# Layer 2 of a four-layer backbone: the pooling mixer done half by half beside the MLPs

## The diff under test

For layer 2, each half is pooled, projected and normed on its own: half 1 beside the up and down products of layer 1's half 0, half 0 beside those of layer 2's half 1. The first 8 columns of half 1 need the last 8 of half 0; they are computed alone for all channels at once by a chain of small operations between the two MLPs (`border_chain`, `border_up`). Meanwhile PE does columns 512 to 1,023 of the first 8 up units, and columns 0 to 511 of them after. Norm 4 now takes its statistics from sums over the chunks made by VectorE, then one fp32 product (as norms 1, 3 and 5 did) and not from bf16 products for each chunk. The statistics of a summed norm that follow a down product are issued after the first up unit, not before it. The modulation tiles are regrouped: up to four a down unit, none beside layer 1's half 0.

```diff
-            for _i, _s in enumerate(_slots):
-                MOD_AT.setdefault((_l, *_ph, _s), []).append((_n, _b[_i % len(_b)]))
-                _n += 1
-        assert _n == 48, _n
+    MODS = {}
+
...
+    mods_at(MOD_PHASES[1], tiles(1, 14, 48), sorted([k for k in range(1, 26)] + [k for k in range(1, 26, 3)]), (0, 1, 2))
+    mods_at(MOD_PHASES[2], tiles(2, 0, 28), [k // 4 for k in range(28)], (0, 3, 4))
+    mods_at(MOD_PHASES[3], tiles(2, 28, 48) + tiles(3, 0, 10),
+            sorted([k for k in range(1, 26)] + [3, 8, 13, 18, 23]), (0, 1, 2))
+    mods_at(MOD_PHASES[4], tiles(3, 10, 38), [k // 4 for k in range(28)], (0, 3, 4))
+    mods_at(MOD_PHASES[5], tiles(3, 38, 40), (4, 5), (0,))
+    mods_at(MOD_PHASES[6], tiles(3, 40, 48), range(8), (0, 1, 2))
+
+    POOL_DVE, POOL_ACT = {0: {}, 1: {}}, {0: {}, 1: {}}
+    for _h, _base in ((1, 10), (0, 13)):
+        for _k in range(24):
+            _s = _base + _k if _base + _k < NJ else NJ + (_base + _k - NJ) // 3
+            POOL_DVE[_h].setdefault(_s, []).append(_k)
+            if _k % 3 == 0:
+                POOL_ACT[_h].setdefault(_s, []).append(_k // 3)
 
     REST_PE = {('out', 1): 0, ('up', 1): 1, **{('up', 4 * (c - 1)): c for c in range(2, C)}}
     REST_ACT = {('out', 1): 2, ('out', 2): 2, ('up', 0): 1, ('up', 1): 2, ('up', 2): 2, ('up', 3): 1}
...
                     unit(('up', l, h, j), w8(g, jj), h_cols(h), (relu, (l, h, j)), h_need(2 * l, h))
-                    flush()
+                    if j or not pending or pending[0][0] not in SUMMED:
+                        flush()
                 give(g, ('up', l, h, q * 4 + 3))
...
+        def pool_units(h):
+            def units(at):
+                if at == 33:
+                    pool_w[0] = take('pool')
+                if at in (33, 34):
+                    R = RING[slot[pool_w[0]]]
+                    for mo in range(4 * (at - 33), 4 * (at - 32)):
+                        gr, mi = mo // 2, mo % 2
+                        ks = (gr * 2, gr * 2 + 1)
+                        unit(('out', 2, h, mo), [R[:, k * 256 + mi * P:k * 256 + (mi + 1) * P] for k in ks],
+                             [y_of(2, k, h) for k in ks], (z, (4, h, mo)), [yrec.at((2, k, h)) for k in ks])
+                if at == 34 and h == 0:
+                    give(pool_w[0], ('out', 2, 0, 7))
+                if at == 36:
+                    stats_of_sums(4, h)
+            return units
+
+        def half_unit(g, j, b, key, drain):
+            narrow[0] = 1
+            p = pair()
+            claim(p, drain)
+            bank[key] = p
+            ws = w8(g, j % 4)
+            for kc in range(C):
+                e.wait_ge(*h_mod.at((4, 1, kc)))
+                ins = e.matmul(PS[p][:, b], lhsT=ws[kc], rhs=H[1][kc][:, b], start=(kc == 0), stop=(kc == 7))
+            ins.then_inc(*mm.up(key))
+
+        def border_up():
+            gs = [take('k8', 'mlp_w1', 2)]
+            for j in range(8):
+                if j == 2:
+                    flush()
+                if j == 4:
+                    gs.append(take('k8', 'mlp_w1', 2))
+                half_unit(gs[j // 4], j, slice(512, 1024), ('half', j), (relu, ('half', j)))
+            narrow[0] = 1
+            p = pair()
+            claim(p, (bdv, 'z'))
+            bank['border out'] = p
+            R = RING[slot[pool_w[0]]]
+            e.wait_ge(*bdv.at('d'))
+            for mo in range(C):
+                for i in range(2):
+                    k = mo // 2 * 2 + i
+                    ins = e.matmul(PS[p][:, mo * 8:mo * 8 + 8], lhsT=R[:, k * 256 + mo % 2 * P:k * 256 + (mo % 2 + 1) * P],
+                                   rhs=DB[:, k * 8:k * 8 + 8], start=(i == 0), stop=(i == 1))
+            ins.then_inc(*mm.up('border out'))
+            give(pool_w[0], 'border out')
+            narrow[0] = 1
+            p = pair()
+            claim(p, (bdv, 'var2'))
+            bank['border stats'] = p
+            e.wait_ge(*bdv.at('zq'))
+            for lo, src in ((0, ZBN), (512, ZSN)):
+                for kc in range(C):
+                    ins = e.matmul(PS[p][:, lo:lo + 8], lhsT=ONESM, rhs=src[:, kc * 8:kc * 8 + 8], start=(kc == 0), stop=(kc == 7))
+            ins.then_inc(*mm.up('border stats'))
+            e.wait_ge(*bdv.at('h'))
+            for j in range(8):
+                half_unit(gs[j // 4], j, slice(0, 512), ('up', 2, 1, j), (relu, (2, 1, j)))
+                if j % 4 == 3:
+                    give(gs[j // 4], ('up', 2, 1, j))
+            for q in range(2, 8):
+                g = take('k8', 'mlp_w1', 2)
+                for jj in range(4):
+                    j = q * 4 + jj
+                    unit(('up', 2, 1, j), w8(g, jj), h_cols(1), (relu, (2, 1, j)), h_need(4, 1))
+                give(g, ('up', 2, 1, q * 4 + 3))
 
...
-                sconv(l)
-            elif l == 3:
-                gb = take('bd')
-                gm = take('k8', 'lru_w_in')
-                narrow[0] = 1
-                mini_rec(1, gm, flush)
-                give(gm, ('mini', 1))
-                lru_both(2, gb, lambda: mini_blocks(gb), lambda g: mini_rec(0, g))
-            out_proj(l)
-            mlp(l)
+        layer0()
+        sconv(1)
+        out_proj(1)
...
+        def pool_steps(h, at, after):
+            for c in POOL_ACT[h].get(at, ()):
+                pool_in(h, c)
+            if at in (34, 35):
+                for mo in range(4 * (at - 34), 4 * (at - 33)):
+                    squares(4, h, mo)
+            steps(after, {36: 1, 38: 5, 39: 7}.get(at, 0))
+
...
+        def layers_1_and_2(side):
+            sconv(1, side)
+            norms = out_proj(1, None)
+            up(1, 1, norms[0], norms[1])
             run_out(norms[0])
             run_out(norms[1])
             for mo in range(C):
-                squares(2 * l + 1, 1, mo)
-            lnB = norm(2 * l + 1, 1)
-            if l == 2:
-                return with_tail(lnB)
-            up(l, 0, None, lnB)
+                squares(3, 1, mo)
+            lnB, outB, outA = norm(3, 1), norm(4, 1), norm(4, 0)
+            for j in range(NJ):
+                pool_steps(1, j, outB)
+                e.wait_ge(*mm.at(('up', 1, 0, j)))
+                e.activation(out=HID[j], in_=PS[bank['up', 1, 0, j]], func=AF.Relu,
+                             bias=V('b1', 32 + j)).then_inc(*relu.up((1, 0, j)))
+                steps(lnB, 1 if j == 1 else 2 if 6 <= j <= 9 else 0)
             for mo in range(C):
-                squares(2 * l + 1, 0, mo)
-                steps(lnB, 2)
-            run_out(lnB)
-            return norm(2 * l + 1, 0)
...
+            if ln in SUMMED and ln % 2 and mo > 1:
+                sum_squares(ln, h, mo - 1)
             e.wait_ge(*mm.at(key))
...
-                if mo > 1:
-                    sum_squares(ln, h, mo - 1)
                 if mo == 7:
                     sum_squares(ln, h, 7)
 
...
+        def pool_part(h, k):
+            c, part = k // 3, k % 3
+            gr = c // 2
+            w, off = POOL_WINDOWS[gr], (0, 1, 3, 7)[gr]
+            hp = HP_AT[h][c]
...
+                    e.memset(hp3[:, 3:4, 264:272], 0.0).then_inc(*pooled.up((h, c, 'pads')))
+                    e.wait_ge(*pooled.at((h, c, 'pads')))
+                e.wait_ge(*hpool.at((h, c)))
+                if h == 0:
+                    e.tensor_scalar(out=hp3[:, 3, 264:272], in0=HPX[:, c, 8:16], scalar1=m_ap, scalar2=None, op0=ALU.mult)
+                e.tensor_scalar(out=hp3[:, 1:4, 0:8], in0=hp3[:, 0:3, 256:264], scalar1=m_ap, scalar2=None, op0=ALU.mult)
+                e.tensor_scalar(out=hp3[:, 0:3, 264:272], in0=hp3[:, 1:4, 8:16], scalar1=m_ap, scalar2=None,
+                                op0=ALU.mult).then_inc(*pooled.up((h, c, 'edge')))
+                e.wait_ge(*pooled.at((h, c, 'edge')))
+                e.scalar_tensor_tensor(out=pa(1, NF, 0), in0=hp[:, 0:NF - 1], scalar=V('side', 0), in1=hp[:, 1:NF],
+                                       op0=ALU.mult, op1=ALU.add).then_inc(*pooled.up((h, c, 'left')))
+                e.wait_ge(*pooled.at((h, c, 'left')))
+                e.scalar_tensor_tensor(out=pa(1, NF - 1, 0), in0=hp[:, 2:NF], scalar=V('side', 1), in1=pa(1, NF - 1, 0),
+                                       op0=ALU.mult, op1=ALU.add).then_inc(*pooled.up((h, c, 2)))
+            elif part == 1:
+                lvl, o, vlo, vhi = 2, 0, 1, NF - 1
+                while lvl < w:
+                    hs = lvl // 2
+                    vlo, vhi = vlo + hs, vhi - hs
+                    e.wait_ge(*pooled.at((h, c, lvl)))
...
+                                          in1=M.unsqueeze(1).broadcast_to([P, n, hw]), op=ALU.mult)
+                ins.then_inc(*pooled.up((h, c, 'ends')))
+                e.wait_ge(*pooled.at((h, c, 'ends')))
+                e.scalar_tensor_tensor(out=segs(y_of(2, c, h), 256), in0=s3[:, :, 8:264], scalar=1.0 / w,
+                                       in1=hp3[:, :, 8:264], op0=ALU.mult, op1=ALU.subtract).then_inc(*yrec.up((2, c, h)))
+
...
```

(179 more changed lines are left out.)

357 lines of the change are left out of this document (201 added, 156 removed).

## The program it belongs to

```python
for i in range(4):                       # layers; mixers: LRU, short conv, pooling, LRU
    sh1, sc1, g1, sh2, sc2, g2 = split(silu(cond) @ w_mod[i] + b_mod[i])
    h = x * (1 + sc1) + sh1
    out = mixer_i(h)
    x = layer_norm(ALPHA * x + g1 * out)
    h = x * (1 + sc2) + sh2
    f = square(relu(h @ w1 + b1)) @ w2 + b2          # 1024 -> 4096 -> 1024
    x = layer_norm(ALPHA * x + g2 * f)

def pool_mixer(x, w, scale):             # layer 2; windows 2, 4, 8, 16 on 256 channels each
    # mean over the window [t - win/2, t + win/2) minus x, then one 256x256 product for each group
    d = concat(pooled) - x
    return einsum('btgc,gcd->btgd', d, w) * scale
```

## Where the time went without the edit

| what | number |
|---|---|
| median of the runs | 2961.64 us |
| profiled execution, its own time | 2968.56 us |
| its span, slowest core (3) | 2967.0 us |
| spans of the 8 cores | 2936.8 to 2967.0 us |
| granted clock of the cores, mean | 0.894 to 0.901 |
| PE busy | 2311.1 us, 78% |
| VectorE (DVE) busy | 1681.1 us, 57% |
| ScalarE (ACT) busy | 1250.1 us, 42% |
| PE share of the chain that ended last | 51% |
| DVE, ACT, issue, DMA shares of that chain | 15%, 10%, 10%, 10% |

### One profiled run, no edit

The page is one execution under the profiler, slowest core; times in us unless marked ns, Lnnn a source line. Parts: engine busy times, 40 slices in busy tenths (PEclk is TensorE's granted clock), DMA queues, the critical chain, the costliest instruction groups (busy, mean ns, idle before and its releaser), DMA issues.

```text
span 2967.0 us, 28526 instructions; the slowest of 8 cores (2936.8 to 2967.0 us)
## 1 busy us (share of the span) xinstructions
PE 2311.1 (78%) x10144; PEld 1007.6 (34%) x10144; DVE 1681.1 (57%) x1932; ACT 1250.1 (42%) x1139; POOL 77.5 (3%) x150
## 2 busy tenths in 40 slices
PE   0655468999999999999799911799999965457995
PEld 0222123344434444444344400244433422122442
DVE  4789876545642665652362388663565657874103
ACT  1668656632322432651032131751155336865312
POOL 0000000000000000000000000000000000000000
PEclk9777679999999999999899955899999987778998
DMA  9431575646764232376564400286633330122342
GB/s 261 158 92 43 139 208 128 153 96 154 191 169 76 43 61 40 79 162 126 124 155 93 80 6 0 64 221 164 141 57 71 72 57 15 29 51 49 71 73 70
DMA packets 63914, 299.74 MB, mean 101 GB/s; under 512 B 7056, under 2 KB 7184, under 8 KB 45600
## 3 DMA queue, kind: packets, MB, share of 16 engines
q0 software_dynamic: 20912, 150.05, 28.3%
q1 hardware_dynamic: 42864, 147.87, 14.7%
HBM read 426.84 MB, written 21.04 MB: 151 GB/s over the span
## 4 chain that ended last, share of the span: by engine, by line
PE 51%; DVE 15%; ACT 10%; issue 10%; DMA 10%; SPq 2%; DVEq 0%; ACTq 0%; POOLq 0%
PE ps L553 49%; DMA arena<-wmodT 8%; DVE arena L1500 2%; DVE arena L1309 2%; DVE arena L1185 1%; PE ps L565 1%; ACT arena L857 1%; DVE arena L1315 1%; PE ps L574 1%; DVE arena L1270 1%; SPq L1952 1%; DVE arena L1749 1%; SPq L1876 1%; ACT arena L1081 1%; DMA arena<-wstream 1%
## 5 line engine op out<-in xcount | busy, mean ns | idle before, releaser
L553 PE MATMUL ps<-arena 128*128 128x512 bf16 x9760 | 2218.6, 390 | 445.9 <-ACT arena L1042 189.3
L553 PEld LDWEIGHTS ps<-arena 128*128 128x128 bf16 x9760 | 966.8, 100 | 1689.7 <-issue 614.6
L1270 DVE SCALAR_TENSOR_TENSOR arena<-ps,arena 128x1024 f32<-128x1024 f32 x112 | 143.5, 1283 | 487.3 <-PE ps L553 487.3
L1185 DVE SCALAR_TENSOR_TENSOR arena<-arena 128x1024 f32<-128x1024 f32 x192 | 231.8, 1221 | 233.0 <-DMA arena<-wmodT 232.7
L828 ACT ACTIVATE arena<-arena 128x1024 f32<-128x1024 f32 x48 | 50.7, 1057 | 570.6 <-DVE arena L1270 495.0
L896 ACT ACTIVATE arena<-ps,arena 128x1024 bf16<-128x1024 f32 x160 | 177.2, 1111 | 264.8 <-PE ps L553 244.0
L1336 DVE TENSOR_TENSOR arena<-arena 128x1024 bf16<-128x1024 bf16 x160 | 109.8, 691 | 200.2 <-ACT arena L896 199.9
L832 ACT ACTIVATE arena<-arena 128x1024 bf16<-128x1024 f32 x64 | 67.5, 1054 | 265.7 <-DVE arena L1270 265.7
L565 PE MATMUL ps<-arena 128*128 128x512 bf16 x256 | 73.0, 412 | 121.6 <-ACT arena L833 114.8
L1500 DVE SCALAR_TENSOR_TENSOR arena<-arena 128x1024 f32<-128x1024 f32 (+1 forms) x96 | 157.3, 1639 | 8.2
L1871 POOL DMA_DIRECT2D arena<-wstream x140 | 74.0, 529 | 2790.9 <-PE ps L553 2729.6
(11 more groups left out here) (153 smaller groups left out, 1318.3 us busy)
## 6 DMA issues: line engine op xcount, KB each, us to landing
arena<-wstream POOLq DMA_DIRECT2D x140, 1024.0 KB, 9.2
arena<-wmodT SPq DMA_DIRECT2D x176, 512.0 KB, 7.2
arena<-wmodT SPq DMA_DIRECT2D x4, 2048.0 KB, 41.5
arena<-xT SPq DMA_DIRECT2D x16, 512.0 KB, 22.5
xsp<-arena SPq DMA_DIRECT2D x8, 512.0 KB, 20.0
xcsp<-arena SPq DMA_DIRECT2D x8, 512.0 KB, 2.6
hfsp<-arena SPq DMA_DIRECT2D x8, 512.0 KB, 2.8
arena<-xcsp SPq DMA_DIRECT2D x8, 512.0 KB, 10.5
```

The costliest lines, as they stand in the source:

```text
L553: ins = e.matmul(PS[p][:, b], lhsT=ws[i], rhs=xs[i][:, b], start=(i == 0), stop=(i == n - 1))
L1185: e.scalar_tensor_tensor(out=wm, in0=wm, scalar=1.0, in1=SB, op0=ALU.mult, op1=ALU.mult, accum_out=MODL[l][:, n:n + 1]).then_inc(*modp.up( ...
L1270: e.scalar_tensor_tensor(out=xa, in0=PS[bank[key]], scalar=der(l, 'z1s' if first else 'z2s', mo), in1=xa, op0=ALU.mult, op1=ALU.add).then_ ...
```

## Expected

Not PE but VectorE's pooling was taken to bound the 209 us gap before layer 2's MLP. Gains of 143 and 7 us less 12 for late tiles give 138: 2961.6 - 138 = about 2823 us, range 2795 to 2860.

## On the chip

The edit saved 4.3% of the run time.

| | before | after |
|---|---|---|
| median of 4 runs each | 2960.65 us | 2828.64 us |
| lowest to highest | 2959.12 to 2961.82 us | 2824.11 to 2847.80 us |
| ratio, 95% interval | | 0.9567 [0.9523, 0.9611] |
| span of the profiled execution, slowest core | 2967.0 us | 2846.4 us |
| mean of the 8 cores' spans | 2949.3 us | 2815.4 us |

The change takes 132 us off the median.

What follows compares the result with a forecast made beforehand.

Steps and rivals of the forecast that it cites:

- a half's pooling takes VectorE 56 us: Layer 2's pooling: some 56 us of VectorE per half against 110 us of up units, so it fits.
- The exposed time: Between layer 1's last down product and layer 2's steady MLP: 199 us mixer and norm, 56 stay, 143 gained.
- Statistics products (eight fp32 matmuls) of norm 4: Norm 4: two fp32 statistics of 6.2 us stay or come, 12 us.
- Norm 3's: Statistics of norm 3, with a wait of about 2 us: 8 us.
- The wait of the two down products for the z additions: Both down products: about 6 us wait each, six sums of 1.22 us stand before the z additions; 13 us.
- The chain for the eight border columns: Some 40 small operations; 10 us hidden behind half units, about 9 us stay.
- the 56: Sum staying or coming in the gap: projection 14, norm 4 12, norm 3 8, border 9, z waits 13 us.
- the whole 209 us of the old gap: From the end of layer 1's last down product, 1700.7 us, to layer 2's steady MLP, about 1910 us.
- Statistics one unit later: Issuing statistics one unit later hides 2 to 3 us of waits in three places, 7 us.
- Lateness of tiles: Two down products with 28 modulation tiles each, some 235 GB/s where the rows have 185: 12 us lost.
- The danger named: VectorE falls behind; four MLP phases and two down products each lose over 25 us: 2975 us; slower, chance 0.03.

## Afterwards

### Why the prediction was right, and where its terms were off

**What was predicted and what came.** 2823 us was forecast, in a range of 2795 to 2860, by a gain of 138 us; 2828.64 us was measured, a gain of 132. The path and the mechanism were right; several terms were off and cancelled, so part of the closeness is luck.

**The main cause.** Before, all pooling of layer 2 stood between two MLPs: PE was busy 19.6 us of 150 there, at a granted clock of 0.55, while VectorE pooled. Now it lies beside full matmuls. On the mean of the cores the stretch from the end of layer 1's first down product to that of layer 2's first fell from 656.9 to 513.0 us. With the pooling steps alone put back in one place, ahead of the projection, everything else left as changed, that stretch took 640.3 us and the kernel 2969.95 us in its one run, among the times before the change in that session (2963.3 to 2979.8 us); on the mean of the cores it was 14 us faster than before (2935.8 and 2949.3 us). So 127 of the 144 us are pooling hidden behind matmuls; the projection, norm 4 and the rest share the other 17. The forecast that a half's pooling takes VectorE 56 us was right (in that run 56 us of work and 7 of waits for its input); that it fits beside the up product was right but for its last steps, below.

**The exposed time.** The step that 199 us of mixer and norm were exposed and 56 would stay, so 143 us gained in the stretch, was met by 143.9, which is luck to the microsecond. Its terms were not each met; they cancelled:

- Statistics products (eight fp32 matmuls) of norm 4 were put at 6.2 us each, from one that ran behind a wait. They took 3.60 us each and now follow full matmuls with no gap: 5 us less than forecast. Norm 3's, forecast at 8 us with their wait, took 3.67 behind a wait of 0.69, nearly 4 us less.
- The wait of the two down products for the z additions (they add a product to the residual and free its PSUM pair), which stand behind six sums on VectorE, was put at 13 us for both. The trace shows 2 x 8.47, and with the last four z additions put ahead of the sums both waits fell to 0.61 and the stretch became 19.2 us shorter (513.0 to 493.8). This term was too small by 6 us, since a late z addition also slows the matmuls behind it: 128 of them took 29.1 to 30.6 us behind the long wait and 27.79 behind the short one. That reordering took the kernel to 0.9474 of before, where the change has 0.9567.
- The chain for the eight border columns was put at 9 us. Leaving it out made the stretch 6.2 us shorter.
- Two waits were missed: 4.3 us in the second set of half units, for a relu that stands behind a step of norm 3 on ScalarE, and 5.1 us in layer 2's first down product for a z addition. The latter is pooling that does not fit: the last five of half 0's 24 pooling steps are placed behind the up units, and the last two of them right before the additions (L1430, four at the end), as core 2 shows:

```profile
1886.66 1.28 DVE L1430 SCALAR_TENSOR_TENSOR arena<-ps,arena 128x1024 f32<-128x1024 f32 x1 [0.35 <-PE ps L588]
1887.86 4.05 DVE L1569 TENSOR_TENSOR arena<-arena 128x1084 f32<-128x1084 f32 x3
1892.02 0.17 DVE L1581 TENSOR_TENSOR arena<-arena 128x8 f32<-128x8 f32 x1
1892.10 0.28 DVE L1582 TENSOR_TENSOR arena<-arena 128x24 f32<-128x24 f32 x2
1892.49 1.23 DVE L1586 SCALAR_TENSOR_TENSOR arena<-arena 128x1024 bf16<-128x1024 f32 x1
1893.64 4.85 DVE L1430 SCALAR_TENSOR_TENSOR arena<-ps,arena 128x1024 f32<-128x1024 f32 x4
```

- These misses add up to some 4 us more than the 56. The statistics of norm 5's half 1, which the change issues one unit later and which were forecast apart, gave 2 to 4 us of it back in the same stretch.
- The clock was left out of the sum. The stretch's matmuls took 0.221 us each and not 0.228, at a granted clock of 0.97 and not 0.88, which is 2190 x 0.007 = 15 us on the slowest cores. By counting only idle time one would have come to 130 us and not to the 148 between these cores. The forecast did not fail for it, as it took the whole 209 us of the old gap, slow matmuls with it, and priced what stays at the full-speed 0.218 us.

The single matmuls show two speeds: those of the fp32 statistics took 592 ns at the least and 1191 to 1194 at the most on every core before, a factor of two. On the slowest core before, their median was 1057 ns (593 to 796 on the others), and after it was 592. The Trainium skill, page "TensorE: Matmul & The Clock Gate", section "What's actually happening", says that the default state is throttled and activity releases it, with two levels, 1.2 and 2.4 GHz. The trace agrees: the granted clock of a stretch, between 0.5 and 1.0, is a mix of the two levels.

**Statistics one unit later.** The change issues the statistics that follow a down product behind the next up unit. The step that this hides 2 to 3 us in three places, 7 us, is only half borne out. At norm 3 of half 0, where they come behind two half units, the wait fell from 5.69 to 0.69 us and at norm 5 of half 1 from 2.24 to none. At norm 1 of half 1, where VectorE waits for a modulation tile, PE instead waits at the first up unit, for the z addition that frees its PSUM pair: 2.7 to 13.8 us on the cores of after, where the statistics had waited 4.4 to 15.2 before, and the time to that norm did not fall (739.8 before, 743.2 after with one unit of 3.5 us more in front of it). There is a unit of slack, not more. This was not run alone.

**Lateness of tiles.** 12 us were forecast for two down products with 28 modulation tiles each, at some 235 GB/s. On the slowest core of after the tiles are late in the first, at the end of layer 0:

```profile
1013.18 5.59 PE L588 MATMUL ps<-arena 128*128 128x512 bf16 x16 [13.39 <-DVE arena L1430]
```

The z addition stands behind tiles that VectorE waited for. Such a wait, 11.4 to 13.6 us, stands on three of the eight cores; the others have 1.3 us or none. The 23.9 us in the up product before it come with a plan of tiles that is unchanged. In the second, layer 1's first down product, nothing was late: on that core PE was busy 104.0 us of 104 while 207 GB/s came in at a DMA share of 0.80. With the regrouping alone put on the old kernel it ran at 1.0015 [0.9991, 1.0039] of before, +4.5 us by its middle. From layer 0's first down product to layer 1's first, the five profiles with the new grouping have 721.4 to 731.3 us on the mean of the cores, 725.8 on average, against 721.4 in the one before. So the term was too large: the price is some 4 us, which these runs do not set apart from none. The danger named, VectorE falling behind everywhere and 2975 us, did not come: VectorE was busy 88.6 of 111 and 84.0 of 105 us in the two fullest phases, and only the last steps of half 0 ran over.

**What stays open.** Layer 3 takes 4 us more (551.1 against 547.0 us, and 551.4 with the regrouping alone). The regrouping is not shown to be its cause: without the border chain, but with the same grouping, it took 547.9. Its waits are as before. On the slowest core of after the first burst of 40 matmuls took 11.63 us where before it was 9.01, and the bursts behind it last 10.5 and 11.6 us in turn, before as well as after; core 0 of after, with a first burst of 9.02 us, has 547.7 us for the layer. What sets the length of the first burst was not tried.

### What to carry to other kernels

- When a mixer on VectorE stands between two full matmul phases and a few border columns are all that ties the halves together, compute those columns alone (6 us here) and lay each half beside the other's MLP (127 us here). Count as gain the whole gap at its slow clock, not only PE's idle time.
- Inside the filled phase, put first on VectorE what frees PSUM, and only then what feeds a later norm: this order alone was worth another 19 us.
- Look at the last steps of the hidden work: what runs over into the phase that consumes it comes back in full as a wait.

### What the runs showed of the hardware

The fp32 product of a 128x128 by 128x512 tile starts every 0.45 us where it follows full matmuls (3.60 us for eight), hardly more than twice a bf16 one at 0.218; behind a wait of 2.2 to 15.7 us eight took 5.1 to 6.7 us on most cores and 3.67 on some. Behind a wait of 8.47 us in a down product the next 128 matmuls took 29.1 to 30.6 us, behind one of 0.61 us 27.79. And bursts of 40 matmuls between equal waits of 11.1 us in layer 3 lasted 10.5 and 11.6 us in turn on the same core, and one program's layer 3 took 547.7 us on one core and 551.3 to 552.7 on the other seven (core 2 of after):

```profile
2390.37 11.67 PE L588 MATMUL ps<-arena 128*128 128x512 bf16 x40 [11.12 <-ACT arena L1222]
2413.34 10.44 PE L588 MATMUL ps<-arena 128*128 128x512 bf16 x40 [11.30 <-ACT arena L1222]
2434.89 11.59 PE L588 MATMUL ps<-arena 128*128 128x512 bf16 x40 [11.11 <-ACT arena L1222]
2457.59 10.49 PE L588 MATMUL ps<-arena 128*128 128x512 bf16 x40 [11.11 <-ACT arena L1222]
```
